# Chunk loop of an RWKV-7 layer: loads in paced pieces of 128 KB, gate products one loop step later, zero rows stored behind the loop

**Profiler page.** How to read it: one execution, slowest core, us unless ns; L and a number is a source line. 1 busy time by engine, 2 the same in 40 slices (tenths; PEclk the granted TensorE clock), 3 DMA queues, 4 the chain that set the end, 5 groups by cost and what they waited for, 6 DMA issues and landing times. The chain is left out here.

```text
span 1502.7 us, 28124 instructions
## 1 busy us (share of the span) xinstructions
PE 1370.2 (91%) x10835; PEld 1071.2 (71%) x10835; DVE 1030.9 (69%) x1374; ACT 854.3 (57%) x1282; POOL 390.1 (26%) x431
## 2 busy tenths in 40 slices
PE   5999897988899889999998699999989899999994
PEld 3476686776774578888876587778777688888872
DVE  5366653556643599999887535775454799998996
ACT  6635551455541368888885425445552488888882
POOL 1022063446550112232323200001120122333312
PEclk9999896989989999999999899999978899999997
DMA  5222300141560689999996341221101899999984
GB/s 176 84 85 84 140 1 15 41 137 58 156 213 0 224 306 390 386 384 382 381 384 230 113 129 57 76 65 57 57 29 62 294 365 386 390 381 377 383 324 174
DMA packets 160579, 299.67 MB, mean 199 GB/s; under 512 B 16974, under 2 KB 32462, under 8 KB 160481
## 3 DMA queue, kind: packets, MB, share of 16 engines
q1 hardware_dynamic: 147968, 269.43, 50.0%
q0 software_dynamic: 11232, 24.61, 4.6%
q10 hardware_dynamic: 1280, 4.26, 0.7%
HBM read 279.96 MB, written 34.60 MB: 209 GB/s over the span
## 5 line engine op out<-in xcount | busy, mean ns | idle before, releaser
L1475 DVE TENSOR_TENSOR moe_wlo<-moe_raw,moe_whi 128x2048 fp32r<-128x2048 f32 x162 | 370.2, 2288 | 43.0 <-ACT moe_whi L1471 38.5
L1471 ACT ACTIVATE moe_whi<-moe_raw 128x2048 fp32r<-128x2048 f32 x192 | 365.3, 1918 | 43.7 <-DMA moe_raw<-in_moe_w_down_dram 19.2
L1482 PE MATMUL all_bank<-moe_whi,moe_xhi 128*128 128x512 f32 x512 | 205.2, 401 | 4.1 <-DVE moe_xlo L1531 4.1
L1483 PE MATMUL all_bank<-moe_wlo,moe_xhi 128*128 128x512 f32 x512 | 200.5, 392 | 0.0
L1484 PE MATMUL all_bank<-moe_whi,moe_xlo 128*128 128x512 f32 x512 | 200.4, 391 | 0.0
L1482 PEld LDWEIGHTS all_bank<-moe_whi,moe_xhi 128*128 128x128 f32 x512 | 96.8, 189 | 26.4 <-DVE moe_xlo L1531 4.4
L1484 PEld LDWEIGHTS all_bank<-moe_whi,moe_xlo 128*128 128x128 f32 x512 | 96.8, 189 | 21.0
L1483 PEld LDWEIGHTS all_bank<-moe_wlo,moe_xhi 128*128 128x128 f32 x512 | 97.1, 190 | 19.0
L1482 PE MATMUL all_bank<-moe_whi,moe_hhi 128*128 128x512 f32 x256 | 100.5, 392 | 4.1 <-issue 2.6
L1484 PE MATMUL all_bank<-moe_whi,moe_hlo 128*128 128x512 f32 x256 | 99.7, 389 | 0.0
L1483 PE MATMUL all_bank<-moe_wlo,moe_hhi 128*128 128x512 f32 x256 | 99.6, 389 | 0.0
(11 more groups left out here) (441 smaller groups left out, 2989.6 us busy)
## 6 DMA issues: line engine op xcount, KB each, us to landing
moe_raw<-in_moe_w_gate_dram SPq DMA_DIRECT2D x64, 1024.0 KB, 12.1
moe_raw<-in_moe_w_up_dram SPq DMA_DIRECT2D x64, 1024.0 KB, 12.5
moe_raw<-in_moe_w_down_dram SPq DMA_DIRECT2D x64, 1024.0 KB, 11.5
attn_xhat<-in_w_kv_dram SPq DMA_DIRECT2D x10, 1024.0 KB, 5.1
out_dram<-all_gain SPq DMA_DIRECT2D x16, 512.0 KB, 5.1
attn_xhat<-in_attn_w_q_dram SPq DMA_DIRECT2D x6, 1024.0 KB, 4.9
all_h<-in_rwkv_w_k_dram SPq DMA_DIRECT2D x4, 1024.0 KB, 9.5
all_h<-in_rwkv_w_v_dram SPq DMA_DIRECT2D x4, 1024.0 KB, 5.0
```

The source lines that it names most:

```text
L1471: nc.scalar.activation(whi[slot % SPLITS][:, :], raw[slot % 6][:, :], ACT.Copy).then_inc(m["hi_ok"], 1)
L1475: nc.vector.tensor_tensor(wlo[slot % SPLITS][:, :], raw[slot % 6][:, :], whi[slot % SPLITS][:, :].bitcast(fp32), ALU.subtract).then_inc(m[ ...
L1482: nc.tensor.matmul(bank[b][:, :], hi[:, k0 + k, :], wh[:, k, :], start=begin and k == 0, stop=False)
L1483: nc.tensor.matmul(bank[b][:, :], hi[:, k0 + k, :], wl[:, k, :], start=False, stop=False)
```

**Timings so far.**

| | before |
|---|---|
| time, median of 3 runs (lowest, highest) | 1503.54 us (1500.58, 1504.72) |
| profiled execution, its own time | 1504.47 us |
| span of its profile | 1502.7 us |
| PE busy in the span | 1370.2 us (91%) |
| chunk loop, from about 264 us to 448.6 us | about 185 us |
| projection behind it, to the next stage's first load | 448.6 to 500.1 us |

**Task.**

```python
y = scan(step, state0, (r, decay, k, v, kk, b))          # kernel: 8 chunks of 64 tokens
y = ((y - mean) * lax.rsqrt(var + GN_EPS)).reshape(bsz, seq, d)
y = y * ln_w + ln_b
bonus = jnp.sum(r * k * r_k, axis=-1, keepdims=True) * v
y = y + bonus.reshape(bsz, seq, d)
h = h + (y * g) @ w_o                                     # kernel: 4 tiles of 128 tokens
# then hier_moe(rmsnorm(h, norm_ffn_g)), whose output buffer starts from rows of zeros
```

**Modification.** Values, gates, norm rows and `w_o` are loaded in pieces of 128 KB. Each piece waits for a level of the inverse of the running chunk (`paced`): `sq_done` or `pow_done` of step c. The loads move by up to one step: tile 1's values from step 3 to 4, tile 2's operands from step 6 to 5, tile 3's operands from step 7 to behind the loop (`c == 8`). The 16 zero-row stores go from two in each step to behind the last chunk. The GpSimd table `todo` moves too: tile 0's gate products from steps 2 and 3 to 3 and 4, tile 1's from 4 and 5 to 5 and 6, all of tiles 2 and 3 to step 7. `gain`, the VectorE operation that waits for them, stays at steps 4 and 6.

```diff
@@ -707,7 +707,7 @@
                "mk_ok": 8, "la_ok": 8, "n_ok": 2, "q_ok": 15, "s_ok": 4,
                "sq_ok": 10, "nt_a": 4, "nt_d": 4, "z_ok": 2, "u_ok": 4, "y_ok": 2,
                "v_in0": 32, "v_in1": 32,
-               "lnw_in": 16, "lnb_in": 16, "vt_in0": 16, "vt_in1": 16, "gt_in0": 16, "gt_in1": 16, "wo_in": 128, "x_in": 16,
+               "lnw_in": 64, "lnb_in": 64, "vt_in0": 64, "vt_in1": 64, "gt_in0": 64, "gt_in1": 64, "wo_in": 512, "x_in": 16,
                "gate_ok": 4, "mu_ok": 1, "cent_ok": 1, "square_ok": 1, "var_ok": 1, "root_ok": 1, "rstd_ok": 1, "norm_ok": 2, "out_ok": 1,
                "turn_done": 2, "zt_a": 1, "zt_d": 1, "o_done": 2, "h_ok": 2, "squared": 1}
         sem = {x: s.sem(x) for x in PER}
@@ -760,41 +760,66 @@
             def tile_rows(d, j):
                 return d[P * j:P * j + P, :].rearrange("p (q c) -> p q c", q=KT)
 
-            def values_of(j):
-                inc(sp.dma_start(VT[j % 2], tile_rows(io["v_dram"], j)), f"vt_in{j % 2}")
-
-            def gates_of(j):
-                inc(sp.dma_start(GT[j % 2], tile_rows(io["g_dram"], j)), f"gt_in{j % 2}")
-
-            def norm_row(dst, x, name):
-                inc(sp.dma_start(dst, io[x].rearrange("a (q c) -> a q c", q=KT).to_broadcast([P, KT, P])), name)
-
-            def projection_rows(kt, c, step):
-                wait(sp, "sq_done", c, step)
-                inc(sp.dma_start(wo(kt), io["rwkv_w_o"][0, P * kt:P * kt + P, :].rearrange("p (q c) -> p q c", q=4)), "wo_in")
+            def values_part(j, x):
+                inc(sp.dma_start(VT[j % 2][:, 2 * x:2 * x + 2, :], tile_rows(io["v_dram"], j)[:, 2 * x:2 * x + 2, :]), f"vt_in{j % 2}")
+
+            def gates_part(j, x):
+                inc(sp.dma_start(GT[j % 2][:, 2 * x:2 * x + 2, :], tile_rows(io["g_dram"], j)[:, 2 * x:2 * x + 2, :]), f"gt_in{j % 2}")
+
+            def norm_part(dst, row, name, x):
+                inc(sp.dma_start(dst[:, 2 * x:2 * x + 2, :], io[row].rearrange("a (q c) -> a q c", q=KT)[:, 2 * x:2 * x + 2, :].to_broadcast([P, 2, P])), name)
+
+            def projection_part(kt, q):
+                inc(sp.dma_start(wo(kt)[:, q, :], io["rwkv_w_o"][0, P * kt:P * kt + P, 256 * q:256 * q + 256]), "wo_in")
+
+            def paced(c, i, n):
+                at = i * (LEVELS - 1) // n
+                wait(sp, "sq_done", c, 1 + at // 2) if at % 2 == 0 else wait(sp, "pow_done", c, 1 + at // 2)
+
+            LEVELS = 10
 
             def operands_of_tiles(c):
                 if c == 2:
                     wait(sp, "ar_ok", 3, 3)
                     wait(sp, "bk_ok", 3, 4)
-                    values_of(0)
-                    norm_row(lnb, "rwkv_ln_b", "lnb_in")
+                    for x in range(4):
+                        paced(c, 2 * x, 8)
+                        values_part(0, x)
+                        paced(c, 2 * x + 1, 8)
+                        norm_part(lnb, "rwkv_ln_b", "lnb_in", x)
                 elif c == 3:
-                    gates_of(0)
-                    norm_row(lnw, "rwkv_ln_w", "lnw_in")
-                    values_of(1)
+                    for x in range(4):
+                        paced(c, 2 * x, 8)
+                        gates_part(0, x)
+                        paced(c, 2 * x + 1, 8)
+                        norm_part(lnw, "rwkv_ln_w", "lnw_in", x)
                 elif c == 4:
-                    gates_of(1)
-                elif c == 6:
+                    for x in range(4):
+                        paced(c, 2 * x, 8)
+                        values_part(1, x)
+                        paced(c, 2 * x + 1, 8)
+                        gates_part(1, x)
+                elif c == 5:
                     wait(sp, "out_ok", 0, 1)
-                    values_of(2)
-                    gates_of(2)
-                elif c == 7:
+                    for x in range(4):
+                        paced(c, 2 * x, 8)
+                        values_part(2, x)
+                        paced(c, 2 * x + 1, 8)
+                        gates_part(2, x)
+                elif c in (6, 7):
+                    if c == 6:
+                        wait(sp, "ar_ok", NC - 1, 3)
+                        wait(sp, "bk_ok", NC - 1, 4)
+                    for i in range(16):
+                        paced(c, i, 16)
+                        projection_part(4 * (c - 6) + i // 4, i % 4)
+                elif c == 8:
                     wait(sp, "out_ok", 1, 1)
-                    values_of(3)
-                    gates_of(3)
-
-            for c in range(NC + 2):
+                    for x in range(4):
+                        values_part(3, x)
+                        gates_part(3, x)
+
+            for c in range(NC + 1):
                 if c < NC:
                     if c >= 2:
                         wait(sp, "rec_done", c - 2, 2)
@@ -803,21 +828,13 @@
                 if c == 2:
                     sp.wait_ge(late_ok, 5)
                     router_weights(sp, g, io, 0)
-                if 2 <= c < 10:
-                    blank_rows(2 * c - 4)
-                    blank_rows(2 * c - 3)
                 operands_of_tiles(c)
-                if c == 6:
-                    wait(sp, "ar_ok", NC - 1, 3)
-                    wait(sp, "bk_ok", NC - 1, 4)
-                    for kt in range(4):
-                        projection_rows(kt, c, kt + 2 if kt < 3 else 5)
-                if c == 7:
-                    for kt in range(4, KT):
-                        projection_rows(kt, c, kt - 2 if kt < 7 else 5)
             wait(sp, "rec_done", NC - 2, 2)
             inc(sp.dma_start(g["h"][:, :, :], io["x"][0].rearrange("(j p) d -> p j d", p=P)), "x_in")
             wait(sp, "x_in", 1, 0)
+            wait(sp, "rec_done", NC - 1, 1)
+            for e in range(16):
+                blank_rows(e)
             sp.wait_ge(blank_st, 16 * 16)
             router_gain(sp, g, io, 0)
             sp.wait_ge(g["moe_in"], 80)
@@ -854,22 +871,21 @@
 
             def gates(j, step):
                 if step == 0:
-                    wait(pool, f"vt_in{j % 2}", j // 2, 16)
+                    wait(pool, f"vt_in{j % 2}", j // 2, 64)
                     inc(nc.gpsimd.tensor_tensor(by_head(VT[j % 2]), by_head(VT[j % 2]), wide(g["bonus"], j), ALU.mult), "gate_ok")
                     return
                 wait(pool, "gate_ok", j, step)
                 if step == 1:
-                    wait(pool, "lnb_in", 0, 16)
+                    wait(pool, "lnb_in", 0, 64)
                     inc(nc.gpsimd.tensor_tensor(VT[j % 2], VT[j % 2], lnb, ALU.add), "gate_ok")
                 elif step == 2:
-                    wait(pool, f"gt_in{j % 2}", j // 2, 16)
+                    wait(pool, f"gt_in{j % 2}", j // 2, 64)
                     inc(nc.gpsimd.tensor_tensor(VT[j % 2], VT[j % 2], GT[j % 2], ALU.mult), "gate_ok")
                 else:
-                    wait(pool, "lnw_in", 0, 16)
+                    wait(pool, "lnw_in", 0, 64)
                     inc(nc.gpsimd.tensor_tensor(GT[j % 2], GT[j % 2], lnw, ALU.mult), "gate_ok")
 
-            todo = {2: [(0, 0), (0, 1)], 3: [(0, 2), (0, 3)], 4: [(1, 0), (1, 1)], 5: [(1, 2), (1, 3)],
-                    6: [(2, 0), (2, 1), (2, 2)], 7: [(2, 3)] + [(3, i) for i in range(4)]}
+            todo = {3: [(0, 0), (0, 1)], 4: [(0, 2), (0, 3)], 5: [(1, 0), (1, 1)], 6: [(1, 2), (1, 3)], 7: [(2, i) for i in range(4)] + [(3, i) for i in range(4)]}
             keys(0)
             inverse_start(0)
             keys(1)
```

**Estimate beforehand.** The prediction took the chunk loop's chain between TensorE and VectorE as the bound. Waits of 20 us plus 4 us of clock minus 12 us saved gave +12 us: 1515 us, range 1504 to 1523.

**After the run.** Slower: a run takes 0.91% more time than it did.

The kernel after takes 1516.78 us (median of 7 runs, 1512.07 to 1520.71) against 1503.54 us before (7 runs, 1498.78 to 1509.94): ratio 1.0091, 95% interval 1.0066 to 1.0116, or 13.7 us slower by the ratio (the medians lie 13.2 us apart). The profiled execution was the longest of the seven, 1520.71 us.

What follows compares the result with a forecast made beforehand.

Steps and rivals of the forecast that it cites:

- The two waits: VectorE at gain(0) and gain(1), steps 4 and 6: starts 15.6 and 8.4 us late, 20 us after faster GpSimd.
- The clock: TensorE's clock should fall after the first wait for late gate products, as in the disturbed chunks; estimated at 4 us.
- what the loads give back: Chunk loop: at most 12 us won if 128 KB pieces cause none of the excess in heavy and neighbouring chunks.
- two heavy chunks: Two chunks of the loop with heavy transfers, 26.4 and 26.3 us, read as 4.1 + 4.0 us of excess.
- quiet chunk: The chunk of the loop with few transfers, 22.3 us, against which the excess of the others was counted.
- Off the path: Zero-row stores and tile 3's operands land during the 50 us of projection or before they are needed; no cost counted.
- the cost of 24 us: What the change adds in the chunk loop: 20 us of waits for late gate products plus 4 us of lower clock.
- the saving of 12 us: What the change removes in the chunk loop: transfer excess, 12 us at most, subtracted whole in the sum.

**Why the prediction was right.**

**The main cause of the measured outcome.** VectorE has to wait for GpSimd's gate products, 12.9 us at `gain(0)` and 6.9 us at `gain(1)`, because the change put the last two products of tiles 0 and 1 into the same loop steps in which `gain` needs them, behind `inverse_start` (and, in step 4, `keys`) on the in-order GpSimd. VectorE is in order as well, so the next chunk's first copy, and TensorE behind it, stood still for 11.6 and 11.8 us. Both directions were tried. With the late table of gate products alone put into the kernel before, it took 1525.8 us against 1503.5 (+22.7, ratio 1.0151, 1.0136 to 1.0166). With the gate products of tiles 0 and 1 put ahead of the steps that need them, and nothing else changed in the kernel after, it took 1498.3 us against 1503.5 (ratio 0.9966, 0.9954 to 0.9978). So beside the new loads the late table cost about 18.8 us (1.0091 / 0.9966 = 1.0125) and the rest of the change brought 5.1 us; counted from the other side, the table cost 22.7 us beside the old loads and the rest brought 22.7 - 13.7 = 9.0 us. The two ways differ by 3.9 us. The timely table is not quite the old one, and stretches without a wait for a gate product moved by about 2 us between these kernels; which of it makes the 3.9 us is not shown.

**The two waits.** The forecast was 15.6 and 8.4 us of delay, less about 4 for GpSimd running faster while VectorE idles: 20 us. The trace after has 12.89 + 6.88 = 19.8 us. The faster GpSimd is seen too: in these two steps the four `inverse_start` operations took 4.85 us before, beside `gain` and `extra` on VectorE, and 3.11 and 3.12 us after, beside an idle VectorE.

**The clock.** A fall of the granted clock after the first wait was forecast, at 4 us. It fell at both: while `gain` and `extra` ran and TensorE had nothing to do, it stood at 0.50, the 1.2 GHz level, and it averaged 0.62 and 0.56 over TensorE's first work afterwards (PE, PEld, DVE, ACT, POOL, PEclk, DMA, GB/s):

```profile
373.90:376.50 2.60, 0.00 (x0) 0.00 (x0) 2.49 (x3) 0.00 (x0) 0.00 (x0) 0.50 0.00 0
377.00:382.00 5.00, 5.00 (x132) 4.60 (x136) 1.25 (x3) 1.92 (x6) 0.00 (x0) 0.62 0.32 90
...
424.40:431.10 6.70, 0.00 (x0) 0.01 (x1) 6.54 (x3) 0.00 (x0) 6.43 (x3) 0.50 0.00 0
431.10:436.00 4.90, 4.88 (x112) 4.56 (x112) 1.06 (x3) 1.74 (x6) 4.11 (x2) 0.56 0.22 60
```

The price is smaller than forecast: in the long stretch with the first wait TensorE was busy 20.99 us, against 18.75 us in the same stretch with the products in time, 2.2 us. The second fall adds little against the kernel before, whose clock was down near its own `gain(1)` too (0.59 from 411.3 to 414.5 us). TensorE: Matmul & The Clock Gate in the Trainium skill, Part 1, says that the gate has just two levels, 1.2 and 2.4 GHz; the stretches at 0.50 and at 1.00 agree.

**The step that was mis-sized: what the loads give back.** It was put at 12 us at most, and the sum took all of it. It was 5.1 us with the gate products in time and 9.0 us with them late. The traces show three reasons.

First, one of the two heavy chunks was read as heavier than it was. Its 26.3 us ran from one load of values to the next and held 688 matmuls, where the quiet chunk of 22.3 us held 612. Cut at `inverse_start`, with 608 matmuls, it took 23.0 us, and 21.1 us in the kernel after: 1.9 us came back, where 4.0 had been counted. The other heavy chunk gave 5.6 us, more than the 4.1 counted.

Second, not every microsecond above a quiet chunk comes from transfers. TensorE has waits for which the trace names no releaser. One stands after 16 of the 32 matmuls of `state_part` (L1192 before) in the heavy stretch: 3.02 us before, 3.88 us with only the late table, 1.98 us with only the zero rows moved, 0.26 us with small loads and the products in time, and none in the kernel after. Three others are no shorter in the kernel after. Of the kernel before, then of the kernel after (timeline of TensorE, idle time in brackets):

```profile
318.65 0.46 PE L1192 MATMUL all_bank<-chunks_sv,chunks_ar 64*64 64x64 f32 x16 [3.02 <-issue]
348.18 0.65 PE L1264 MATMUL all_bank<-chunks_pw 64*64 64x128 f32 x12 [1.54 <-issue]
355.59 0.69 PE L1249 MATMUL all_bank<-chunks_pw 64*64 64x64 f32 x32 [1.28 <-issue]
368.09 0.34 PE L1264 MATMUL all_bank<-chunks_keyed,chunks_low 64*64 64x64 f32 x5 [1.23 <-issue]
...
412.75 1.01 PE L1249 MATMUL all_bank<-chunks_low,chunks_keyed 64*64 64x64 f32 x26 [2.17 <-issue]
```

```profile
343.13 0.65 PE L1280 MATMUL all_bank<-chunks_pw 64*64 64x128 f32 x12 [1.81 <-issue]
350.55 0.69 PE L1265 MATMUL all_bank<-chunks_pw 64*64 64x64 f32 x32 [1.56 <-issue]
363.24 0.33 PE L1280 MATMUL all_bank<-chunks_keyed,chunks_low 64*64 64x64 f32 x5 [1.43 <-issue]
```

The waits of 1.54, 1.28 and 1.23 us have their twins after, 0.2 to 0.3 us longer, beside pieces of 128 KB. They are not fixed: in the three other runs the same places hold anything from no wait to 2.08 us. The one of 2.17 us has none there, so it may belong to the transfers; with only the zero rows moved it is 0.64 us.

Third, part of what was saved in one step was lost in another. With small loads and the products in time, the 26.5 us stretch fell to 20.7, but the next one rose from 23.8 to 26.0. It holds one of the three waits, 2.08 us long here, and behind it the clock stood at 0.50 from 344 to 348 us:

```profile
342.18 0.65 PE L1280 MATMUL all_bank<-chunks_pw 64*64 64x128 f32 x12 [2.08 <-issue]
```

TensorE was busy 21.98 us in that stretch. In the kernel after, the same wait is 1.81 us, the clock stays at 1.00 and TensorE was busy 19.14 us. What TensorE waits for at these places is not named in the trace, so it stays open.

**The cost had a term that was not in it.** `gain(1)` and `extra(1)` took 2.96 and 3.25 us beside GpSimd's products for tile 2, against 1.46 and 1.63 us with the products in time: 3.1 us more. With the late table alone put into the kernel before they took 2.96 and 3.24 us too. The 19.8 us of waits plus these 3.1 us come to 22.9, where 22.7 us were measured. That this fits so well is partly chance: the lower clock, `gain(0)` and `extra(0)` at 1.22 us each instead of 1.46 and 1.63, and 2.1 us more in the two stretches ahead of `gain(0)` are in the 22.7 us as well.

**Off the path, as forecast.** The zero-row stores and the operands of tile 3 were expected to land in time beside the projection. The 16 stores were issued from 460.6 to 478.9 us and the last gain row at 484.1, ahead of the stage's end at 513.8; tile 3's last gate product ended at 461.9, and TensorE's products ran without a gap.

The total, +12 us forecast, +13.7 us measured, came out close partly by luck, because two errors met. Against the kernel with the products in time, the cost of 24 us was 5.2 us too high and the saving of 12 us 6.9 us too high; against the kernel with only the late table, they were 1.3 and 3.0 us too high.

**What to carry to other kernels.**

When work is moved on an in-order engine, look up the step in which its consumer waits, and add up what stands ahead of it in the producer's queue: durations from the trace before gave 24 us for waits that measured 19.8 us, and 20 us once the faster GpSimd was allowed for. Side work that moves by one loop step can cost more than the new loads that it was moved for give back. Count as savings only waits that follow the transfers; one that comes back at the same instruction with small loads is not shown to be theirs. And compare stretches that hold the same number of instructions.

**What the runs showed of the hardware.**

Two operations of 128x1024 fp32 with two SBUF inputs each, one on VectorE and one on GpSimd, can slow each other down: VectorE 1.23 us beside an idle GpSimd and 2.96 to 3.25 us beside a working one, GpSimd 2.34 us alone and 3.15 and 3.17 us beside VectorE. The first GpSimd product that overlapped `gain(1)` took 1.90 us, as long as alone, so there VectorE alone paid. GPSIMD Engine Reference in the Trainium skill, section Specifications, says that GpSimd shares its SBUF interfaces with VectorE and that VectorE instructions with two SBUF inputs contend with it; the trace agrees.

The wait of TensorE at `state_part` was longest with heavy transfers beside it, although ScalarE and GpSimd write its operands and no load does: 3.02 and 3.88 us at DMA shares of 0.72 and 0.77. With only the zero rows moved it was 1.98 us at a share of 0.03, right behind 0.88; with small loads and the products in time, 0.26 us at a share of 0.00. So the transfers seem to have a part in it, though it also stands with hardly any beside it, and its cause is not shown.
